# A decoder layer with 32 experts on one core: per-layer projection and additions moved to earlier pairs, four-row units of down in pairs 5 to 14

**Trace summary.** How to read it: one execution, slowest core, us unless ns; L and a number is a source line. 1 busy time by engine, 2 the same in 40 slices (tenths; PEclk the granted TensorE clock), 3 DMA queues, 4 the chain that set the end, 5 groups by cost and what they waited for, 6 DMA issues and landing times.

```text
span 1176.4 us, 12321 instructions
## 1 busy us (share of the span) xinstructions
PE 1144.4 (97%) x5336; PEld 573.3 (49%) x5336; DVE 276.3 (23%) x735; ACT 112.3 (10%) x238; POOL 1.4 (0%) x8
## 2 busy tenths in 40 slices
PE   9999999999999999989999999999999999999997
PEld 8868886643343443524444344444444444434344
DVE  3124312334212131202121212121212111312124
ACT  1124410200000000000000000000000010000022
POOL 0000000000000000000000000000000000000000
PEclk9999999999999999989999999999999999999999
DMA  9833349599999999999999999999999999999981
GB/s 345 331 143 143 143 178 398 215 383 417 428 427 427 427 427 429 436 430 431 430 432 427 430 431 432 430 432 431 431 431 430 424 426 426 428 428 426 415 335 37
DMA packets 40664, 443.10 MB, mean 377 GB/s; under 512 B 5128, under 2 KB 9888, under 8 KB 19872
## 3 DMA queue, kind: packets, MB, share of 16 engines
q1 hardware_dynamic: 40272, 441.99, 89.6%
q10 hardware_dynamic: 304, 0.28, 0.1%
q0 software_dynamic: 32, 0.01, 0.0%
HBM read 441.22 MB, written 1.05 MB: 376 GB/s over the span
## 4 chain that ended last, share of the span: by engine, by line
PE 76%; DMA 22%; ACT 1%; issue 0%; DVE 0%; SPq 0%; DVEq 0%
PE bank L1612 25%; DMA slot<-in_w_gate_up 14%; PE bank L1317 11%; PE bank L1692 8%; PE bank L1711 7%; PE bank L1544 5%; PE bank L1583 4%; DMA slot<-in_w_down 3%; PE bank L1460 2%; PE bank L1862 2%; DMA down_slot<-in_w_gate_up 2%; DMA down_slot<-in_w_down 2%; PE bank L1552 2%; PE bank L1726 1%; PE bank L1325 1%; ACT gates L693 1%
## 5 line engine op out<-in xcount | busy, mean ns | idle before, releaser
L1612 PE MATMUL bank<-slot,gates 128*64 128x512 f32 x1648 | 428.9, 597 | 10.2 <-DMA slot<-in_w_gate_up 9.2
L1612 PEld LDWEIGHTS bank<-slot,gates 128*64 128x64 f32 x1648 | 141.6, 138 | 243.8 <-issue 241.7
L1612 PE MATMUL bank<-down_slot,gates 128*64 128x512 f32 x384 | 149.2, 600 | 3.7 <-DMA slot<-in_w_gate_up 3.7
L1100 DVE TENSOR_SCALAR xnT<-bank 128x256 f32<-128x256 f32 x64 | 27.2, 425 | 348.5 <-PE bank L1612 348.2
L1692 PE MATMUL bank<-slot,gates 128*64 128x512 f32 x320 | 99.1, 595 | 2.8 <-ACT gates L693 1.0
L1711 PE MATMUL bank<-slot,gates 128*64 128x512 f32 x432 | 99.2, 595 | 2.1 <-ACT gates L693 2.1
L805 ACT ACTIVATE xnT<-xnT 128x256 f32<-128x256 f32 x64 | 26.7, 417 | 772.1 <-DVE xnT L1100 772.1
L1544 PEld LDWEIGHTS bank<-xnT,h 128*128 128x128 f32 x480 | 87.3, 267 | 11.8 <-issue 11.8
L1544 PE MATMUL bank<-xnT,h 128*128 128x128 f32 x480 | 90.0, 346 | 0.0
L1317 PE MATMUL bank<-xnT,slot 128*128 128x256 f32 x384 | 83.5, 379 | 0.0
L1612 PEld LDWEIGHTS bank<-down_slot,gates 128*64 128x64 f32 x384 | 46.3, 138 | 65.0 <-issue 64.8
(11 more groups left out here) (236 smaller groups left out, 759.2 us busy)
## 6 DMA issues: line engine op xcount, KB each, us to landing
slot<-in_w_gate_up SPq DMA_DIRECT2D x26, 4096.0 KB, 28.2
slot<-in_w_gate_up SPq DMA_DIRECT2D x42, 2048.0 KB, 24.1
slot<-in_w_down SPq DMA_DIRECT2D x25, 2048.0 KB, 26.2
slot<-in_w_down SPq DMA_DIRECT2D x10, 4096.0 KB, 24.3
down_slot<-in_w_gate_up SPq DMA_DIRECT2D x12, 2048.0 KB, 29.6
down_slot<-in_w_gate_up SPq DMA_DIRECT2D x6, 4096.0 KB, 26.8
slot<-in_w_gate_up SPq DMA_DIRECT2D x18, 1024.0 KB, 12.3
down_slot<-in_w_down SPq DMA_DIRECT2D x4, 4096.0 KB, 27.7
```

What stands on the lines that cost most here:

```text
L1100: v.tensor_scalar(glu[b], psum[:, 0:CHUNK:2], LIMIT, None, ALU.min).then_inc(clip_sem, 1)
L1612: last = mm(bank[4 + n][c, :], xg[:, r * m + j, c], w[:, CHUNK * n:CHUNK * (n + 1)], start=False, stop=(m == steps - 1 and j == r - 1), sk ...
```

**Starting point.**

| | before |
|---|---|
| time, median of 3 (lowest to highest) | 1178.19 us (1177.95 to 1178.19) |
| profiled execution: time / span | 1178.2 us / 1176.4 us |
| granted clock of TensorE, mean | 0.994 |
| TensorE busy | 1144.4 us (97%) |
| VectorE busy | 276.3 us (23%) |
| ScalarE busy | 112.3 us (10%) |
| moved by DMA | 443.10 MB, mean 377 GB/s over the span |
| chain that ended last | PE 76%, DMA 22%, ACT 1% |

**Reference program.**

```python
def moe_block(hn, w_router, b_router, w_gate_up, b_gate_up, w_down, b_down):
    ...
    def expert_block(args):
        xb, e = args
        gu = xb @ w_gate_up[e] + b_gate_up[e]          # (1024 -> 2048)
        glu = jnp.minimum(gu[:, ::2], SWIGLU_LIMIT)
        lin = jnp.clip(gu[:, 1::2], -SWIGLU_LIMIT, SWIGLU_LIMIT)
        act = glu * jax.nn.sigmoid(SWIGLU_ALPHA * glu) * (lin + 1.0)
        return act @ w_down[e] + b_down[e]             # (1024 -> 1024)
    ...

def reference(x, p, mix_norm, w_in, ...):
    h = x
    for i in range(DEPTH):
        h = h + mixer_block(h, ...)
        h = h + moe_block(rms_norm(h, ffn_norm[i]), w_router[i], b_router[i],
                          w_gate_up[i], b_gate_up[i], w_down[i], b_down[i])
        ple_gate = jax.nn.sigmoid(rms_norm(h, ple_norm[i]) @ w_ple_gate[i])
        h = h + ple_gate * (p[i] @ w_ple_proj[i])      # p: (256, 256), w_ple_proj: (256, 1024)
    return rms_norm(h, final_norm)
```

**Modification.** The pair of the projection is 4 instead of 12, and the pair of the additions 3 instead of 6. gate_up is wide in pairs 6 to 12 (before: 5 to 12), down in pairs 5 to 14 (before: 5 to 11). The projection's place in the ring is followed by an empty one. Its products come between the transposes of the activations and down, instead of behind down, and VectorE saves its half of them ahead of down's results. The weights of possible overflow jobs go to another slot.

```diff
-PROJ_PAIR = 12
-ADD_PAIR = 6
-WIDE_FROM = 5
+PROJ_PAIR = 4
+ADD_PAIR = 3
+WIDE_FROM, WIDE_TO = 6, 12
 def wide(p, kind="gu"):
-    return WIDE_FROM <= p <= PROJ_PAIR if kind == "gu" else WIDE_FROM <= p < PROJ_PAIR
+    return WIDE_FROM <= p <= WIDE_TO if kind == "gu" else WIDE_FROM - 1 <= p < PAIRS - 1
...
     if _p == PROJ_PAIR:
-        STREAM.append(("proj", _p, 0, 0))
+        STREAM += [("proj", _p, 0, 0), None]
...
-        job_gu = halves(slot[2]) + halves(slot[3])
+        job_gu = halves(slot[0]) + halves(slot[3])
...
                     for n in range(2):
-                        actE.wait_ge(proj_done, n + 1)
+                        actE.wait_ge(proj_done, n + 3)
                         copy(proj[:, 0, 512 * n:512 * (n + 1)], bank[4 + n][:, :]).then_inc(proj_act, 1)
...
+                if p == PROJ_PAIR:
+                    for n in (2, 3):
+                        dve.wait_ge(proj_done, n - 1)
+                        v.tensor_copy(proj[:, 1, 512 * (n - 2):512 * (n - 1)], bank[4 + n][:, :]).then_inc(proj_dve, 1)
                 dve.wait_ge(ct_done, p + 1)
...
-                if p == PROJ_PAIR:
-                    for n in (2, 3):
-                        dve.wait_ge(proj_done, n + 1)
-                        v.tensor_copy(proj[:, 1, 512 * (n - 2):512 * (n - 1)], bank[4 + n][:, :]).then_inc(proj_dve, 1)
...
-                if p == PROJ_PAIR + 1:
-                    pe.wait_ge(proj_dve, 2)
...
             def p_transposes():
                 pe.wait_ge(ld_tail["p"], 16)
+                pe.wait_ge(at_saved, 2 * PROJ_PAIR + 1)
...
                         comb_transpose(bank[5], ct_done)
-                        if p == PROJ_PAIR:
-                            p_transposes()
...
                     act_transposes(p, 0)
                     act_transposes(p, 1)
+                    if p == PROJ_PAIR:
+                        p_transposes()
+                        pe.wait_ge(ld_tail["ple_proj"], 16)
+                        pe.wait_ge(pT_saved, 1)
+                        for n in (2, 3, 0, 1):
+                            if n == 1:
+                                pe.wait_ge(at_saved, 2 * p + 2)
+                            projection(n)
+                        pe.wait_ge(proj_act, 2)
+                        pe.wait_ge(proj_dve, 2)
...
                     down_pair(p)
-                if p == PROJ_PAIR:
-                    pe.wait_ge(ld_tail["ple_proj"], 16)
-                    pe.wait_ge(pT_saved, 1)
-                    pe.wait_ge(ct_saved, p + 1)
-                    for n in range(4):
-                        if n >= 2:
-                            pe.wait_ge(y_saved, DN * p + n - 1)
-                        projection(n)
-                    pe.wait_ge(proj_act, 2)
```

**Outcome.** The kernel now needs 0.59% more time.

| | before | after |
|---|---|---|
| time, median (lowest to highest) | 1178.19 us (1177.95 to 1178.54) | 1185.83 us (1184.28 to 1186.85) |
| ratio, 95% interval | | 1.0059 (1.0047 to 1.0070) |
| span of the profiled execution | 1176.4 us | 1183.9 us |
| granted clock of TensorE, mean | 0.994 | 0.993 |
| moved by DMA | 443.10 MB | 443.10 MB |

The kernel became slower by 7.6 us, 0.6%. The units that down takes in pairs 5 to 14 after the change are the wide ones, eight rows a partition (4 MB), and not the four-row units that the title names; four rows is the narrow form.

A forecast was written before the change was run, and what follows sets the result against it. Weight transfers bound the expert pairs, TensorE and the final norm the end. Pair 14's wide down adds 6.6 us, a lower clock some 2.5 us, vanishing short waits take off under 1 us: +6 to +9 us, 1185.0 us, range 1180.5 to 1188.5.

The forecast's parts named there:

- The stream of weights sets the pace, and most of the change falls in its slack: Expert pairs: DMA full at 426 to 432 GB/s, about 58.7 us a pair whatever TensorE does; no gap in the stream.
- TensorE's lateness behind the projection: Pair 4: TensorE falls some 17 us behind, covered by transfers in flight for 30 to 40 us ahead.
- The 8 MB more of wide units: Weight stream: wide units move 431 instead of 428 GB/s, worth under 0.1 us.
- 7.1 us of products move behind the landing of pair 14's down: Pair 14: wide down starts only with both halves there, about 1073.7 us; 7.1 us less 0.5 us slack, +6.6 us.
- The lower clock behind the wait: Pair 14: idle time ahead of down's products may lower TensorE's clock, some 2.5 us lost.
- What comes back: Pair 15 and last down: 0.5 us of slack is taken off; short waits under 1 us disappear.
- the 0.5 us of slack: Pair 15: TensorE's 0.50 us idle before the last gate_up transfer at 1108.39 us, subtracted from the 7.1 us.
- short waits of under 1 us in the last down: Last down: short waits for its last pieces, under 1 us, were to disappear.
- The other side, a stream that ends earlier by running at 432 GB/s throughout: Pairs' stream ends earlier, pair 14's wait hidden: 1176 us; chance of faster by over 0.2% 0.10.

**Why the prediction was right, and which steps of it missed.**

The main cause is the wide form of down in pair 14. A wide down takes its weights in units of 4 MB and multiplies both halves in one step; the narrow form takes 2 MB units and multiplies the first half while the second still lands. Put into the kernel before together with the empty ring place that it needs, the wide down of pair 14 made it 7.8 us slower (1187.47 against 1179.70 us), of which the empty place can be some 0.7 us. The whole change made it 7.6 us slower (1185.83 against 1178.19 us), and with pair 14 alone made narrow again 5.5 of these 7.6 us went. A wide down starts only when both experts' whole weights are there, and pair 14 is so near the end that TensorE can't make the delay up. The forecast of 1185.0 us rested on this.

Point by point:

- **The stream of weights sets the pace, and most of the change falls in its slack: held.** Both kernels move 443.10 MB, and the engines run dry at the same place, near 1145 us. The prediction read 426 to 432 GB/s from the slices; they are 415 to 436. With down narrow in pairs 12 to 14 and projection, additions and empty place as changed, the ratio was 1.0001 (0.9991 to 1.0011). TensorE's lateness behind the projection was put at some 17 us; it was 13.9 us at the start of down in pair 4. Projection, transposes and copies took 9.2 us (479.25 to 488.45 us) and not 11, and ahead of them TensorE was 4.7 us late from the additions and not 5.9. The size was off and cost nothing that could be measured: transfers issued from 440 to 520 us in the kernel before landed 28.9 to 42.7 us later, so that much was in flight. The 8 MB more of wide units, priced at under 0.1 us, come to 0.13 us by the prediction's own rates (428 and 431 GB/s), which changes nothing. The Trainium skill, "DMA: Bandwidth & Descriptors", section "Where 436 GB/s comes from", puts the ceiling of the ports into SBUF at about 435 GB/s and says that for transfers between HBM and SBUF a lower limit of about 358 GB/s binds. The slices of both traces, nearly all of it weights from HBM, agree with the first and not with the second: 421 to 436 GB/s in pairs 5 to 14. The measurement decides.
- **7.1 us of products move behind the landing of pair 14's down: held.** Before, the first half ran from 1066.22 to 1073.3 us under the landing of the second. After, it starts at 1073.52. Behind it stand the second half, gather, bias and three steps of gate_up, 34.1 us of TensorE, and in the kernel before the stream brings the last gate_up 34.6 us after that landing (1073.71 to 1108.35 us). The old order fitted with 0.50 us to spare; the new one doesn't.
- **The lower clock behind the wait: right in kind, mis-sized.** The prediction allowed some 2.5 us for it, carried over from a wait of 3.71 us in the kernel before. Here, behind 3.65 us, the granted clock was 0.51 for the 3.4 us from 1074.4 us, and the first half took 8.78 instead of 7.09 us: 1.7 us. The Trainium skill, "TensorE: Matmul & The Clock Gate", section "HAM oscillation — how this bites in real kernels", describes such waits for DMA, behind which the next products start at the lower clock. The trace agrees but for the start: here the first 0.9 us of products still ran at the higher one. That the lower clock costs time at the end, and not only on the engine, is shown by the kernel in which pair 14 is narrow and pair 13 wide: filling pair 13's wait of 6.5 us with six products that nobody reads took it from 1.0021 (1.0011 to 1.0030) to 1.0002 (0.9993 to 1.0011) of the time before. In the changed kernel, with both waits filled, the first product of the gated output came 72.8 us behind the landing of pair 14's down instead of 74.5, the same 1.7 us.
- **What comes back: nearly held.** The prediction took off the 0.5 us of slack and left short waits of under 1 us in the last down open. 7.1 + 1.7 us, less the 0.3 us by which that landing was earlier (1073.43 against 1073.71 us), make the 8.5 us by which gather starts later (1089.62 against 1081.16 us). In gate_up of pair 15, 0.7 us come back, since the waits for its transfers are gone, and 0.2 us in the last down. That leaves 7.6 us at the first product of the gated output.
- **The prediction missed pair 13.** It named pair 14 as the only wide down that reaches the end. In the changed kernel with pair 14 alone made narrow, 2.2 us stayed (1181.87 against 1179.70 us); with 13 and 14 narrow nothing did (1.0001, 0.9992 to 1.0010). A wide down behind a narrow gate_up finds TensorE done early: 6.5 to 7.8 us of idle time, then the lower clock, then two halves in a row. A narrow pair takes TensorE about 53 us and the stream 58.7 us, so 5.7 us are made up in each. The delay of pair 13, 7.1 + 2.65 us, less 5.7, leaves by this estimate about 4 us at down of pair 14, and 4.4 us are seen (1070.62 against 1066.22 us). Of the 2.65 us, which are the lower clock, filling the wait gave 2.4 back. In the changed kernel itself this stays hidden in pair 14's own wait, which is 3.65 us long instead of the 7.76 us with pair 14 alone wide. That is why the sum came out right all the same: this part of it was luck, since the prediction had no term for pair 13.
- **The other side, a stream that ends earlier by running at 432 GB/s throughout: did not happen.** The slices of pairs 5 to 14 are between 421 and 436 GB/s after the change and between 424 and 432 before.

Left open by the times: with both waits filled the changed kernel took 1.0048 (1.0031 to 1.0065) of the time before, against 1.0059 (1.0047 to 1.0070) unfilled. The two intervals overlap, so the 1.7 us stand on the rows of one trace of each kernel.

**What to carry to other kernels.**

When transfers set the pace, a coarser unit costs nothing as long as the consumer makes the delay up before the last landing. Count it back from the end: the work that moves behind a landing, less what each later stage makes up, is what the end gets. So keep the last units fine, here those of the last two pairs, and take coarse ones only where enough stages follow. A wait that the coarse unit opens can also lower TensorE's clock behind it, as the waits of 3.65 to 7.76 us did here, and this has to go into the same sum.

**What the runs showed that was not expected.**

Useless products made a kernel faster: six matmuls of 128x512 in a wait of 6.5 us took off 2.2 us (ratio 1.0021 to 1.0002), because the down behind them ran at full clock. They ended about 1 us before the landing (1014.3 against 1015.2 us), so they delayed nothing.

A wait of 2.0 to 2.7 us could be followed by the lower clock or not. In the kernel with pairs 13 and 14 narrow, the 32 products of gate_up behind 2.71 us of idle time took 8.67 us. In the kernel with pair 14 alone narrow, 32 products behind idle times of 1.98 and 2.00 us took 8.78 us each time. But in the kernel before 2.11 us were followed by full clock (7.09 us), and with the wide down of pair 14 added to it 2.70 us were too:

```profile
1055.13 7.09 PE L1612 MATMUL bank<-slot,gates 128*64 128x512 f32 x32 [2.70 <-DMA slot<-in_w_gate_up]
```
